# Moving the second norm's weights into the up-projection weights, and its scaling to ScalarE

**Profile.** How to read it: one execution, slowest core, us unless ns; L and a number is a source line. 1 busy time by engine, 2 the same in 40 slices (tenths; PEclk the granted TensorE clock), 3 DMA queues, 4 the chain that set the end, 5 groups by cost and what they waited for, 6 DMA issues and landing times.

```text
span 761.4 us, 11944 instructions; the slowest of 8 cores (757.8 to 761.4 us)
## 1 busy us (share of the span) xinstructions
PE 663.8 (87%) x4397; PEld 324.3 (43%) x4464; DVE 498.4 (65%) x461; ACT 321.7 (42%) x420; POOL 205.6 (27%) x202
## 2 busy tenths in 40 slices
PE   0667549977778897999999999999999999999995
PEld 0334325444343444444444444444444444444442
DVE  4999969789796645776776776777777632222222
ACT  5896546443434534445445444444444111111111
POOL 3843200210202032454354343343333110000000
PEclk9987769999879999999999999999999999999999
DMA  8945981492564620364434433113110543333210
GB/s 252 330 107 159 163 258 30 134 220 94 152 159 140 170 83 28 60 107 84 84 56 83 84 56 56 29 29 55 29 28 1 201 146 110 111 110 114 87 73 31
DMA packets 35225, 81.97 MB, mean 108 GB/s; under 512 B 4960, under 2 KB 15056, under 8 KB 35136
## 3 DMA queue, kind: packets, MB, share of 16 engines
q1 hardware_dynamic: 26592, 61.11, 24.8%
q0 software_dynamic: 8576, 20.09, 15.8%
HBM read 79.12 MB, written 22.96 MB: 134 GB/s over the span
## 4 chain that ended last, share of the span: by engine, by line
PE 74%; DVE 12%; issue 5%; DMA 5%; ACT 2%; POOL 1%; SPq 1%; DVEq 0%; ACTq 0%; POOLq 0%
PE ps L775 40%; PE ps L814 21%; PE ps L631 6%; PE ps L560 3%; DMA um<-sb_uJ 2%; DMA sb_x1b<-x 1%; DMA sb_u<-um 1%; PE ps L619 1%; DVE sb_x L1212 1%; DVE sb_hM L1244 1%; DVE sb_pt L1147 1%; PE ps L542 1%; DVE sb_tB L1271 1%; DVE sb_Gp L1155 1%; DVE sb_pt L1187 1%
## 5 line engine op out<-in xcount | busy, mean ns | idle before, releaser
L775 PE MATMUL ps<-sb_h,sb_w_up 128*128 128x512 bf16 x1372 | 312.6, 379 | 6.0 <-DVE sb_cvt L1236 3.8
L1035 ACT ACTIVATE sb_cvt<-ps,sb_vecs 128x1024 f32<-128x1024 f32 (+1 forms) x88 | 106.0, 1204 | 167.1 <-PE ps L777 90.5
L1234 DVE SCALAR_TENSOR_TENSOR sb_cvt<-ps,sb_vecs,sb_cvt 128x1023 f32<-128x1023 f32 (+1 forms) x88 | 112.8, 1282 | 84.2 <-ACT sb_cvt L1035 84.2
L775 PEld LDWEIGHTS ps<-sb_h,sb_w_up 128*128 128x128 bf16 x1408 | 112.7, 97 | 129.3 <-issue 5.0
L1509 POOL TENSOR_TENSOR sb_actT<-sb_cvt 128x1024 bf16<-128x1024 f32 (+1 forms) x44 | 103.5, 2353 | 205.9 <-DVE sb_cvt L1236 186.1
L814 PE MATMUL ps<-sb_w_dn,sb_actT 128*128 128x512 bf16 x689 | 151.2, 379 | 0.9 <-issue 0.2
L1236 DVE SCALAR_TENSOR_TENSOR sb_cvt<-ps,sb_vecs,sb_cvt 128x1022 f32<-128x1022 f32 x88 | 112.8, 1282 | 9.2
L814 PEld LDWEIGHTS ps<-sb_w_dn,sb_actT 128*128 128x128 bf16 x704 | 68.7, 98 | 83.2 <-issue 0.4
L1417 POOL TENSOR_SCALAR sb_stae<-sb_stat 128x1 f32<-128x1 f32 (+2 forms) x43 | 16.5, 383 | 314.0 <-ACT sb_yo L1070 143.0
L1070 ACT ACTIVATE sb_yo<-sb_xd 128x1024 f32<-128x1024 f32 (+1 forms) x17 | 18.0, 1057 | 129.9 <-DVE sb_xd L1403 129.9
L1403 DVE TENSOR_TENSOR sb_xd<-sb_xd,ps 128x1024 f32<-128x1024 f32 (+1 forms) x17 | 20.7, 1220 | 64.5 <-PE ps L814 64.5
(11 more groups left out here) (218 smaller groups left out, 605.5 us busy)
## 6 DMA issues: line engine op xcount, KB each, us to landing
sb_x<-x SPq DMA_DIRECT2D x22, 512.0 KB, 9.7
sb_w_up<-w_up POOLq DMA_DIRECT2D x22, 512.0 KB, 6.4
x<-sb_x SPq DMA_DIRECT2D x16, 512.0 KB, 3.5
sb_xd<-x SPq DMA_DIRECT2D x16, 512.0 KB, 4.0
y<-sb_yo SPq DMA_DIRECT2D x16, 512.0 KB, 2.9
sb_w_dn<-w_down POOLq DMA_DIRECT2D x22, 256.0 KB, 7.8
sb_stg<-w_in SPq DMA_DIRECT2D x8, 512.0 KB, 13.9
sb_x1b<-x SPq DMA_DIRECT2D x6, 512.0 KB, 8.5
```

What stands on the lines that cost most here:

```text
L775: ins = e.matmul(o[:, i * 512:(i + 1) * 512], lhsT=w, rhs=h2[2 * u + i][:, k, 0:512], start=(k == 0), stop=(k == 7))
L1035: e.activation(out=cvt[:, n % 2, gv, 0:1024 - c0], in_=bank(2 * pair(h), 2)[:, c0:1024], func=AF.Identity, scale=cw(ch, 2), bias=cb(ch)).t ...
L1234: STT(out=c1, in0=p1, scalar=cw(ch, 1), in1=c1, op0=ALU.mult, op1=ALU.add).then_inc(o.up(s_v))
```

**Old kernel.**

- time, median of 3: 762.6 us
- the profiled execution: its time, its span: 762.51 us, 761.4 us
- TensorE busy: 663.8 us (87%)
- DVE busy: 498.4 us (65%)
- ScalarE busy: 321.7 us (42%)
- GpSimd busy: 205.6 us (27%)
- 300 to 340 us: TensorE, DVE, ScalarE busy of 40: 39.74, 25.64, 18.34 us
- 340 to 600 us: TensorE, DVE, ScalarE busy of 260: 258.19, 186.90, 121.19 us
- a ScalarE pass over 128x1024 f32 (L1070), mean: 1057 ns
- `w_up` slices: 22 loads of 512 KB, issue to landing: 6.4 us

**Reference program.**

```python
def _rmsnorm(x, g):                      # g: 1024 weights
    y = x * rsqrt(mean(x * x) + EPS)
    return y * g
# one layer, x: (2048, 1024) per core
h = _rmsnorm(x, norm_mix_g)
u, v = split(h @ w_in)                   # 512 + 512
y_s5 = gelu(s5_scan(u)); y_s5 = y_s5 * sigmoid(y_s5 @ w_glu)
y_pool = pool(v)                         # trailing windows 2, 4, 8, 16
x = x + concat(y_s5, y_pool) @ w_out
h = _rmsnorm(x, norm_ffn_g)              # the second norm
hup = h @ w_up                           # 1024 -> 2 x 2816
conv = conv_b + causal_conv3(hup)
x = x + (gelu(conv[:, :2816]) * conv[:, 2816:]) @ w_down
y = _rmsnorm(x, norm_final_g)
```

**Patch.** The norm's weights go into `vecs` (8 more columns), one per input channel. `w_up` arrives in f32 in staging tiles of half a slice (128x4x256), and ScalarE writes it to the bf16 slots with four passes of 256 columns a half, each scaled by the channel's weight. The second norm's tiles are scaled by ScalarE with the reciprocal root alone; DVE's pass and `g2B` go. The loads into staging are issued by GpSimd for the first three slices and by SyncE for the others.

```diff
+        def normed2(b, t):                       # ScalarE
+            e.wait_ge(s_rs2, 4 * b + t + 1)
+            e.wait_ge(s_sq2, 4 * b + t + 1)
+            c = 17 + 4 * b + t
+            e.activation(out=xn2[t][:], in_=x2[t][:], func=AF.Copy, scale=rstd[:, c:c + 1]).then_inc(s_xn2)
+        def scale_wup(f, h):                     # ScalarE
...
+            for k in range(4):
+                ins = e.activation(out=w_up[f % 3][:, 4 * h + k, :], in_=src[:, k, :], func=AF.Copy, scale=V(V_G2 + 4 * h + k))
+            ins.then_inc(s_wsc)
@@ ScalarE, block b
+            if b >= 2:
+                normed2(b - 2, 3)
             tanh_gate(b - 1)
...
+            if b == 3:
+                scale_wup(0, 0)
+                scale_wup(0, 1)
             square2(b - 1, 0)
             square2(b - 1, 1)
             gelu_y(b)
             square2(b - 1, 2)
+            normed2(b - 1, 0)
             evac_pool(b)
+            normed2(b - 1, 1)
             square2(b - 1, 3)
+            normed2(b - 1, 2)
             if b == 2:
                 e.wait_ge(s_sys, 1)
                 e.activation(out=ygS[:], in_=yS[:], func=AF.Gelu).then_inc(s_syg)
...
             if b == 3:
+                scale_wup(1, 0)
+                scale_wup(1, 1)
                 e.wait_ge(s_xas, 1)
                 e.wait_ge(s_tr1, 17)
                 e.activation(out=xn1[0][0:NS, :], in_=xs2[0:NS, :], func=AF.Square, ...).then_inc(s_sqs)
+                normed2(b - 1, 3)
+                e.wait_ge(s_rsS, 1)
+                e.wait_ge(s_sqs, 1)
+                e.activation(out=xn1[0][0:NS, :], in_=xs2[0:NS, :], func=AF.Copy, scale=rstd[0:NS, 33:34]).then_inc(s_xns)
@@ ScalarE, behind the blocks
         tanh_gate(last)
+        scale_wup(2, 0)
         gate(0)
         tap2(1)
         gate(1)
+        scale_wup(2, 1)
         for t in range(4):
             square2(last, t)
         tap2(2)
+        for t in range(4):
+            normed2(last, t)
         for t in range(4):
             evac_tr2(last, t)
         gate(2)
         for n in range(3, 2 * NF):
             tap2(n)
             gate(n)
+            for h in (1, 0):
+                f, u = UNITS[n - h]
+                if u == 1 and f + 3 < NF:
+                    scale_wup(f + 3, h)
@@ DVE
-            STT(out=xn2[t][:], in0=x2[t][:], scalar=rstd[:, c:c + 1], in1=g2B[:], op0=ALU.mult, op1=ALU.mult).then_inc(o.up(s_xn2))
...
-            normed2(b - 1, 0)
...
-            normed2(b - 1, 1)
...
-            normed2(b - 1, 2)
...
-            normed2(b - 1, 3)
...
-        for t in range(4):
-            normed2(last, t)
@@ loads
-                    e.dma_start(out=w_up[f % 3][:], in_=w_up_d[f + 3]).then_inc(s_wup[f % 3], 16)
+                e.dma_start(out=wsd[h][:], in_=w_up_d[f, :, 4 * h:4 * h + 4, :]).then_inc(s_wsd[h], 16)
```

More of the change, by code:

```diff
@@ L32 @@
 TL = NS + 4
-V_G1, V_PS, V_DS, V_CW, V_CB, V_IC, V_IO, V_HP, V_IE, V_D8 = 0, 8, 12, 16, 148, 192, 256, 320, 321, 338
-NV = 370
+V_G1, V_PS, V_DS, V_CW, V_CB, V_IC, V_IO, V_HP, V_IE, V_D8, V_G2 = 0, 8, 12, 16, 148, 192, 256, 320, 321, 338, 370
+NV = 378
 SP_ARE, SP_AIM, SP_LDT, SP_BRE, SP_BIM, SP_CRE, SP_CIM = 0, 16, 32, 48, 304, 560, 816
@@ L66, in build_program @@
     dk_d = din("dk", [32, 512])
-    g2b_d = din("g2b", [128, D])
     g3b_d = din("g3b", [128, D])
@@ L192, in build_program @@
     xn2 = [sb("xn2_%d" % i, [128, D], BF16, o_ + 2048 * i) for i in range(4)]; o_ += 8192
-    g2B = sb("g2B", [128, D], F32, o_)
+    wsm = [sb("wsm0", [128, 4, 256], F32, WI + 8224), sb("wsm1", [128, 4, 256], F32, WI + 8224 + 4096), sb("wsm2", [128, 4, 256], F32, o_)]
     sin9 = sb("sin9", [128, NE, NQ], F32, o_)
@@ L210, in build_program @@
     w_dn = sb("w_dn", [128, NF, D], BF16, BG + 90816)
+    wsd = [sb("wsd0", [128, 4, 256], F32, BG + 135872), sb("wsd1", [128, 4, 256], F32, BG + 4096 * (NF - 1))]
     hupX = sb("hupX", [128, 2 * NF, TL], F32, BG + 147232 - 3520)
@@ L225, in build_program @@
     sem = lambda name: st.enter_context(nc.semaphore("s_" + name))
-    s_vecs, s_s5p, s_idb, s_wglu, s_poolw, s_wout, s_g2b, s_g3b = (sem(n) for n in ("vecs", "s5p", "idb", "wglu", "poolw", "wout", "g2b", "g3b"))
+    s_vecs, s_s5p, s_idb, s_wglu, s_poolw, s_wout, s_g3b = (sem(n) for n in ("vecs", "s5p", "idb", "wglu", "poolw", "wout", "g3b"))
     s_stg = [sem("stg%d" % i) for i in range(8)]
@@ L234, in build_program @@
     s_pst, s_h0, s_cst = sem("pst"), sem("h0"), sem("cst")
-    s_wup = [sem("wup%d" % i) for i in range(3)]
+    s_wsm = [sem("wsm%d" % i) for i in range(3)]
+    s_wsd = [sem("wsd%d" % i) for i in range(2)]
     s_wdn = sem("wdn")
@@ L247, in build_program @@
     s_sie, s_syg, s_sth, s_sqs = sem("sie"), sem("syg"), sem("sth"), sem("sqs")
-    s_c2, s_gelu, s_fif, s_gx, s_sq3 = (sem(n) for n in ("c2", "gelu", "fif", "gx", "sq3"))
+    s_c2, s_gelu, s_fif, s_gx, s_sq3, s_wsc = (sem(n) for n in ("c2", "gelu", "fif", "gx", "sq3", "wsc"))
     s_v, s_lr, s_lrn, s_ang, s_g, s_cc, s_kd, s_h8, s_ps2, s_pw = (sem(n) for n in ("v", "lr", "lrn", "ang", "g", "cc", "kd", "h8", "ps2", "pw"))
@@ L449, in _ @@
         u_in(1)
-        e.dma_start(out=g2B[:], in_=g2b_d).then_inc(s_g2b, 16)
         e.wait_ge(s_xn1, 12)
@@ L492, in _ @@
             x2_store(last, t)
+        for f in range(3, NF):
+            for h in range(2):
+                if f == 3:
+                    e.wait_ge(s_op, 4 * NBLK)
+                    if h == 1:
+                        e.wait_ge(s_xn2, 4 * NBLK)
+                        for t in range(4):
+                            e.wait_ge(s_x2st[t], 16 * NBLK)
+                else:
+                    e.wait_ge(s_wsc, 2 * (f - 1) + h + 1)
+                e.dma_start(out=wsd[h][:], in_=w_up_d[f, :, 4 * h:4 * h + 4, :]).then_inc(s_wsd[h], 16)
         e.wait_ge(s_up, 4 * NF)
@@ L763, in up @@
             if u == 0:
-                e.wait_ge(s_wup[f % 3], 16 * (f // 3 + 1))
+                e.wait_ge(s_wsc, 2 * f + 2)
             for gv in range(2):
@@ L895, in square2 @@
             e.activation(out=xn2[t][:], in_=x2[t][:], func=AF.Square, scale=1.0 / 32.0, accum_out=stat[:, c:c + 1]).then_inc(s_sq2)
+        def normed2(b, t):
[4 more added lines that the diff above has]
+        def scale_wup(f, h):
+            n = 2 * f + h
+            if f < 3:
+                i = (0, 1, 0, 1, 2, 2)[n]
+                src = wsm[i]
+                e.wait_ge(s_wsm[i], 16 * (1, 1, 2, 2, 1, 2)[n])
+                if n == 0:
+                    e.wait_ge(s_xn1, 17)
+                if n == 2:
+                    e.wait_ge(s_y1, NBLK)
+                if n == 4:
+                    e.wait_ge(s_xns, 1)
+                    e.wait_ge(s_xs2st, 16)
+            else:
+                src = wsd[h]
+                e.wait_ge(s_wsd[h], 16 * (f - 2))
+                if h == 0:
+                    e.wait_ge(s_up, 2 * unit[(f - 3, 1)] + 2)
+            for k in range(4):
+                ins = e.activation(out=w_up[f % 3][:, 4 * h + k, :], in_=src[:, k, :], func=AF.Copy, scale=V(V_G2 + 4 * h + k))
+            ins.then_inc(s_wsc)
         def evac_tr2(b, t):
@@ L1355, in _ @@
                     op0=ALU.add, op1=ALU.mult).then_inc(o.up(s_smx))
-            if b == 3:
-                e.wait_ge(s_rsS, 1)
-                STT(out=xn1[0][0:NS, :], in0=xs2[0:NS, :], scalar=rstd[0:NS, 33:34], in1=g2B[0:NS, :], op0=ALU.mult, op1=ALU.mult).then_inc(o.up(s_xns))
         taps(0)
@@ L1468, in halo, with wup_stage @@
             e.tensor_copy(out=v_sb[:, :, 0:16], in_=v_sb[:, :, BT:BT + 16]).then_inc(s_halo)
+        def wup_stage(n, i):
+            e.dma_start(out=wsm[i][:], in_=w_up_d[n // 2, :, 4 * (n % 2):4 * (n % 2) + 4, :]).then_inc(s_wsm[i], 16)
         def inv2(b, t):
@@ L1488, in _ @@
                 inv1(t1(b + 2, 2), 2)
-            if b == 2:
-                e.wait_ge(s_xn1, 17)
-                e.dma_start(out=w_up[0][:], in_=w_up_d[0]).then_inc(s_wup[0], 16)
             if b == 3:
-                e.wait_ge(s_y1, NBLK)
-                e.dma_start(out=w_up[1][:], in_=w_up_d[1]).then_inc(s_wup[1], 16)
+                e.wait_ge(s_i, 8 * NBLK)
+                wup_stage(0, 0)
+                wup_stage(1, 1)
+                wup_stage(4, 2)
+                e.wait_ge(s_wsc, 1)
+                wup_stage(2, 0)
+                e.wait_ge(s_wsc, 2)
+                wup_stage(3, 1)
             for t in range(4):
@@ L1499, in _ @@
                 inv_rms(33, NS, s_sqs, 1, s_raS, s_rsS)
-                e.wait_ge(s_xns, 1)
-                e.wait_ge(s_xs2st, 16)
-                e.dma_start(out=w_up[2][:], in_=w_up_d[2]).then_inc(s_wup[2], 16)
+                e.wait_ge(s_wsc, 5)
+                wup_stage(5, 2)
         def product(n):
@@ L1510, in product @@
             if u == 1:
-                if f + 3 < NF:
-                    e.wait_ge(s_up, 2 * n + 2)
-                    e.dma_start(out=w_up[f % 3][:], in_=w_up_d[f + 3]).then_inc(s_wup[f % 3], 16)
                 if f == 0:
@@ L1550, in _pack_inputs @@
```

(3 more changed lines are left out.)

**After the run.** Change in run time: +0.42%.

The changed kernel takes 766.1 us (median of five, beside 762.8 us for the kernel before in the same runs). The ratio is 1.0042, 95% interval 1.0026 to 1.0058: slower by about 3.2 us. One of the five executions, 877.69 us, had the four cores of one die at a lower clock (0.80) and is left out of the ratio. The forecast was 766.9 us.

The account below looks back on a forecast made before the run. From about 298 us on TensorE was taken to run almost without gaps, so only what moves that stretch's start or starves it counts. Terms -3.1 + 1.6 + 1.3 + 4.5 = +4.3 gave 766.9 us, range 761.5 to 771.5.

Parts of the forecast that it names:

- +4.5 from 4 x 1.06 and a transpose: Unit 2 to unit 3: four normalisations on ScalarE between tap and evacuation, a transpose behind, delay TensorE by 4.5 us.
- The gain at block 2: Where block 2 begins: DVE no longer waits for the last reciprocal root and normalises, so its rotation starts 3.1 us earlier.
- The loss at block 3: Where block 3 begins: ScalarE runs two normalisations before the sample GELU, which TensorE awaits; +1.6 us after slack.
- The first entry into the up-projection: ScalarE gets two normalisations, eight weight passes and the sample's scaling before evacuating its transposed tiles; +1.3 us after slack.
- The steady stretch: ScalarE's work per unit rises from 3.5 to about 5 us against TensorE's 7.5, staging loaded a unit ahead; 0.
- the four terms: Block 2 -3.1 us, block 3 +1.6, first entry into the up-projection +1.3, second entry +4.5.
- The rival: Block 2's gain repeats at block 3, second entry loses only 2 us; about 760.5 us; chance of faster 0.13.
- the second entry: TensorE's resumption at unit 3 after ScalarE's tap and four tile evacuations; forecast to lose 4.5 us.

**Why the prediction was right.**

The forecast was 766.9 us in a range of 761.5 to 771.5, with slower as the likely outcome; the change measured 766.1, slower by 3.2 us (ratio 1.0042, 1.0026 to 1.0058).

**The main cause.** The last block's four tile normalisations, moved from DVE to ScalarE, stand in ScalarE's queue between the convolution tap of unit 2 and the evacuation of the transposed tiles that unit 3 needs. TensorE starts unit 3 at 16.5 us after unit 2 instead of 12.4, 4.1 us later. With these four passes alone put back on DVE the step from unit 2 to unit 3 was 12.4 us and the ratio to the kernel before 0.9991, 3.9 us better than the change. With three of them kept on ScalarE but moved up between the squares, where it idled, the step was 13.4 us and the ratio 1.0000. So it is the place in the queue that costs: four passes behind the tap cost 4.1 us, one costs 1.0. The prediction had +4.5 from 4 x 1.06 and a transpose; the four passes took 4.26 us.

**The gain at block 2.** The prediction said -3.1 us, since DVE no longer waits for the last reciprocal root and then normalises before it starts the rotation (its multiplication of the block's chunk states by `tabc` and `tabs`). The stretch between the rotations of blocks 1 and 2 went from 52.9 to 49.1 us: -3.8. The 3.1 was the DVE time between the end of pooling and the rotation; that part went from 3.85 to 0.70 us on every core, -3.2, so the step was right. The rest, 0.6 us, lies between the rotation of block 1 and the end of pooling (49.0 to 48.4 us), and its cause stays open.

**The loss at block 3.** Said +1.6 us, because the sample GELU stands behind two normalisations in ScalarE's queue; measured +1.1 (48.5 to 49.6 us). The GELU came 1.7 us later and TensorE idled 4.76 us until it, in place of 2.68; 0.6 us of that were slack, because DVE itself had two normalisations to run there before. In all four kernels with these passes on ScalarE the stretch was 49.6, and 48.3 with them on DVE.

**The first entry into the up-projection.** Said +1.3 us for normalisations and eight weight passes ahead of the evacuation of the transposed tiles; measured +1.1 (11.3 to 12.3 us). With the weight passes alone taken out it was 11.3 again, and with all normalisations put back on DVE and the weight passes kept it was 11.3 as well: ScalarE has room for either and not for both. Eight weight passes took 3.30 us together there.

**The steady stretch.** Said 0 for the further weight passes, 152 of them, with the staging loaded a unit ahead and the same bytes loaded. TensorE was busy 220.00 us of the 220 between 340 and 560 us, with ScalarE at 151.74 us where it had 104.55. With all weight passes kept and all normalisations on DVE, the kernel was 2.2 us faster than before (0.9971, 0.9954 to 0.9988). So the passes are nearly free, but not wholly. Where one slice's load came late, ScalarE waited for it with the next taps behind, and TensorE stalled. Timeline of core 0 of the changed kernel:

```profile
326.89 3.30 ACT L936 ACTIVATE sb_w_up<-sb_wsd,sb_vecs 128x256 bf16<-128x256 f32 x8 [0.75 <-DMA sb_wsd<-w_up]
330.10 2.28 ACT L1092 ACTIVATE sb_cvt<-ps,sb_vecs 128x1024 f32<-128x1024 f32 x2
...
334.31 0.59 PE L788 MATMUL ps<-sb_h,sb_w_up 128*128 128x512 bf16 x2 [0.78 <-DVE sb_cvt L1295]
```

That load was issued when ScalarE had freed its staging tile, at 319.62 us, and took 7.2 us to land; the median is 3.7. Such stalls, of 0.3 to 1.3 us between 328 and 340 us, stand in each of the four kernels with staging, on one or two cores, each behind such a late load, and in neither of the two without. On the mean of eight cores of the changed kernel they cost 0.2 us (below). The same bytes were read from HBM, but in f32 they are twice as many to write on chip: 93 GB/s in place of 58 between 340 and 560 us.

The passes were priced at 0.4 us each by extending the line through 512 and 1024 columns, and 3.30 us for eight bears it out. The record of a single one is 0.50 us, since neighbours overlap. By the Trainium skill's page "ScalarE: Activation LUTs", section "What ACT_TABLE_LOAD costs", an ACTIVATE takes 186 ns and 0.833 ns an element, with about 93 ns more for each pointer operand, and neighbours overlap by about 93 ns; for 256 columns with a pointer scale that is an estimate of 0.49 us alone and 0.40 in a row. This trace agrees, at 0.499 and 0.41.

**What was left out.** From unit 3 to the down-projection the changed kernel takes 0.7 us more (294.2 to 295.0). Two terms make it up. The first is TensorE's clock. On core 2 of the changed kernel TensorE resumed at 295.16 us, and the windows show half clock (0.50, the 1.2 GHz level) to 300 us; on the same core of the kernel before it resumed at 297.66 and half clock also ended shortly after 300. So it ran 5.3 us at half clock instead of 2.8, and the stretch took 1.2 us more (295.3, 294.1). Windows of core 2, changed kernel, then the kernel before (PEclk is the third figure from the end):

```profile
296.00:298.00 2.00, 2.00 (x9) 0.80 (x8) 0.00 (x0) 0.00 (x0) 1.94 (x1) 0.50 0.00 0
298.00:300.00 2.00, 2.00 (x8) 0.72 (x7) 0.00 (x0) 0.00 (x0) 0.41 (x1) 0.50 0.00 0
300.00:302.00 2.00, 2.00 (x13) 0.93 (x12) 0.00 (x0) 0.39 (x1) 0.00 (x0) 0.88 0.00 0
```
```profile
298.00:300.00 2.00, 2.00 (x9) 0.81 (x8) 0.00 (x0) 0.00 (x0) 1.82 (x1) 0.50 0.00 0
300.00:302.00 2.00, 2.00 (x14) 0.84 (x12) 0.00 (x0) 0.00 (x0) 0.53 (x1) 0.88 0.00 0
```

By the clock in the trace, TensorE ran 5.0 to 5.6 us at half clock behind the start of unit 3 on four cores of the changed kernel and 3.0 to 3.3 on the four others, against 2.7 to 3.4 on all eight of the kernel before; why some cores pay and others do not, no run shows. The mean is 4.2 us against 3.2, and half of the difference, 0.5 us, is lost. The second term is the staging. With half of the time at half clock taken off, the stretch is 292.6 to 292.7 us on every core of the kernel before and 292.6 to 292.8 without weight passes and staging. In the changed kernel it is 292.7 on six cores, 293.0 on core 7 and 293.5 on core 0, where weight passes waited 0.19 and 0.75 us for their load (on core 2 one waited 0.45 us and TensorE lost nothing): 0.2 us on the mean. The start of the first rotation moved by 0.4 us the other way, within what it differs by between kernels. Added up: -0.4 - 3.8 + 1.1 + 1.1 + 0.2 + 4.1 + 0.7 = +3.0 us, against 3.2 measured.

**How near it came.** Each of the four terms had the right sign and cause. All four came out lower than said (-3.8 for -3.1, +1.1 for +1.6, +1.1 for +1.3, +4.1 for +4.5), 1.8 us together, and what was left out took back 0.5. That is the +4.3 of the forecast against +3.0.

**The rival.** That the gain repeats at block 3 and the second entry loses only 2 us did not happen. The evacuations stand behind all four normalisations on the same engine, and the tap ahead of those waits for unit 2's projection, so none ran while TensorE still projected. With the normalisations on ScalarE the entry's loss fell under 2 us only in the kernel that had three of the four passes moved up in its queue. The rival's 760.5 us also does not follow from its terms: with a second gain of 3.1 at block 3 and 2 us at the entry the sum is -2.9, 759.7 us.

**What to carry to other kernels.**

Moving a pass to an engine with half its time free is not free: look at what stands behind the new place in that engine's queue, at each hand-over, and put the pass into a gap ahead of the wait that ends last. 64 us of passes in the steady stretch cost 0.2 us here, and that by late loads, and 4 us at one hand-over cost 4. A pass that waits for a load also holds up all that stands behind it in its queue. When a factor is folded into weights, first ask whether the pass that stays is cheaper where it is: the kernel that left it on DVE as a one-tensor multiply was 2.2 us faster than before, the one that moved it away 3.2 slower.

**What the runs showed of the hardware that I had not expected.**

A DVE pass over 128x1024 from f32 to bf16 took 1.28 us as a multiply by a per-partition scalar and by a second tensor, and 0.75 us as a multiply by the scalar alone; ScalarE takes 1.14 for the latter. The Trainium skill's page "VectorE: DVE Perf Modes", section "What auto-detection actually checks", says that an operation with a single source takes the double-rate mode 2x_2P when source and output are in SBUF and their outermost dimensions are both even or equal. The durations agree with that; no run here switched the mode alone.

GpSimd's one-column steps for the reciprocal root grew longer beside DVE's two-tensor pass. Timeline of the kernel before, then of the changed one, at the last tile:

```profile
286.41 3.67 DVE L1219 SCALAR_TENSOR_TENSOR sb_xn<-sb_x,sb_rstd,sb_g2B 128x1024 bf16<-128x1024 f32 x3
...
287.95 1.01 POOL L1417 TENSOR_SCALAR sb_stae<-sb_stat 128x1 f32<-128x1 f32 x1 [2.52 <-ACT sb_xn L895]
289.11 1.38 POOL L1419 TENSOR_TENSOR sb_rstd<-sb_stae,sb_mhalf 128x1 f32<-128x1 f32 x1
```
```profile
287.77 0.22 POOL L1466 TENSOR_SCALAR sb_stae<-sb_stat 128x1 f32<-128x1 f32 x1 [2.52 <-ACT sb_xn L908]
288.13 0.56 POOL L1468 TENSOR_TENSOR sb_rstd<-sb_stae,sb_mhalf 128x1 f32<-128x1 f32 x1
```

With the normalisations off DVE the two took 0.78 us in place of 2.39, so part of what DVE waited for was lengthened by DVE itself. Over all cores the second step took 1.39 us (median of 24) when it ran beside the two-tensor pass, 0.86 (16) beside the one-tensor pass in the kernel that has it, and 0.57 with DVE idle. The Trainium skill's page "SBUF — State Buffer", section "Who interferes with whom", says that a DVE instruction with two SBUF inputs contends with a GpSimd instruction that reads SBUF; these rows agree, though the contention was not isolated by a run.
